# A two-layer mixer network with a mixture of experts on one core: first up product of the feed-forward in two other banks, last block turned inside a product, last down product by column halves, and stages before it reordered

## The diff under test

The pieces of the diff, by stage:

- Start: the first turns of `x` stand ahead of the turns of the small rows; seven row loads go to SyncE's queue; the weight loads wait for no small load; the gains are loaded on SyncE's queue behind the second and third slab instead of on ScalarE's.
- Layer 0: norms and rotations of the heads go from VectorE to GpSimd (`norm_heads`, `rope`), VectorE keeping the scales (`head_scales`); the turns of the memory input stand inside products; the search for the best keys stands between the last products, but for its last two parts.
- Layer 1: the two halves of the compressed branch are taken one after the other; its mask is applied to the scale and not to the probabilities.
- Feed-forward: the first up product writes two of the banks `G`, the first turn stands within the second up product, the last turn within the last but one down product, and the last down product goes by column halves, with the residual sum of each half behind it. The last block's split values have tiles of their own.
- Experts: the weights of the first group's slots are gathered behind the second up product.

```diff
+        def up_bank(b, j, c):
+            return G[2 * (L[b.l]["mo"][0].index % 2) + c] if isinstance(j, int) and j == 0 else TB[c]
...
             for n, s in enumerate(plan.loads):
-                if n == 0:
-                    sp.wait_ge(flag("rows_in"), 16 * 16)
-                    sp.wait_ge(flag("positions_in"), 16)
+                if n == 2:
+                    for n_, name in enumerate(("dsa_q_norm", "dsa_k_norm", "moba_q_norm", "moba_k_norm", "nsa_q_norm",
+                                               "nsa_kcmp_norm", "nsa_ksel_norm", "nsa_kwin_norm")):
+                        load(gains[:, n_, :], a[name].broadcast_to([P, DH]), "gains_in")
+                if n == 3:
+                    for l in range(2):
+                        load(mem_q_gain[:, l, :], a["mem_q_norm"][l:l + 1, :].broadcast_to([P, P]), "more_gains_in")
+                        load(mem_k_gain[:, l, :], a["mem_k_norm"][l:l + 1, :].broadcast_to([P, P]), "more_gains_in")
+                    load(pos_rows[:, 0:DH], a["nsa_cmp_pos_k"][0], "more_gains_in")
+                    load(pos_rows[:, DH:P], a["nsa_cmp_pos_v"][0], "more_gains_in")
+                    load(w2[:, 0, :], a["nsa_cmp_w2_k"][0], "more_gains_in")
+                    load(w2[:, 1, :], a["nsa_cmp_w2_v"][0], "more_gains_in")
                 if n == 1:
                     sp.dma_start(MEMIN, a["mem"][0].rearrange("(c p) n -> p c n", p=P)).then_inc(flag("mem_in"), 16)
                 if isinstance(s, Experts):
@@ -708,7 +730,7 @@
             step(pool.memset(cmp_keep[:, :, :], 1.0))
             for c in range(C):
...
+            def norm_heads(v, first, gs):
+                n = v.shape[2]
+                r = s_y[:, first:first + C * n].rearrange("p (c h) -> p c h", c=C).unsqueeze(3).broadcast_to([P, C, n, DH])
+                step(pool.tensor_tensor(v, v, r, ALU.mult))
+                for u_, g in gs:
+                    m = u_.shape[2]
+                    ins = pool.tensor_tensor(u_, u_, gains[:, g, :].unsqueeze(1).unsqueeze(1).broadcast_to([P, C, m, DH]), ALU.mult)
+                step(ins)
+                return rope(v, ROPET)
+            va, vq, vk = heads(Z0, AQ, 9, DH), heads(Z0, BQ, 8, DH), heads(Z0, BK, 8, DH)
+            pool.wait_ge(flag("gains_in"), 16 * 8)
+            pool.wait_ge(flag("rotation"), 1)
+            pool.wait_ge(slab_act, L[0]["in"][1].done_act)
+            pool.wait_ge(slab_dve, L[0]["in"][1].done_dve)
+            step(rope(heads(Z0, IQ, 9, 32), ROPET, 4))
+            for n in range(4):
+                pool.tensor_copy(COPIES[:, :, 32 * n:32 * n + 32], Z0[:, :, IK:IW])
+            pool.wait_ge(flag("head_scales"), 1)
+            step(norm_heads(va, 0, [(va[:, :, 0:8, :], N_AQ), (va[:, :, 8:9, :], N_AK)]))
+            for n in range(2):
+                ins = pool.tensor_copy(COPIES[:, :, P + DH * n:P + DH * n + DH], Z0[:, :, AK:AV])
+            ins.then_inc(flag("qk_ready0"), 1)
+            for n, v, first, g in ((1, vq, 20, N_BQ), (2, vk, 36, N_BK)):
+                pool.wait_ge(flag("head_scales"), n + 1)
+                norm_heads(v, first, [(v, g)]).then_inc(flag("qk_ready0"), 1)
+                pool.wait_ge(flag("qk_ready0"), n + 1)
             scale_probs(items0(), L[0]["heads"])
             scale_probs(items_mem(0), L[0]["mheads"])
@@ -911,18 +962,18 @@
                         act.activation(ahi[:, 2 * k:2 * k + 2, :], G[k][:, :].rearrange("p (k t) -> p k t", k=2),
...
+            act.wait_ge(flag("cols_ready"), 1)
+            for part in range(2):
+                to_t(L[0]["hturn"], range(2 * part, 2 * part + 2), gain_of(G_MIX[0]), ahi)
+                split_to(part + 1)
             act.wait_ge(flag("x_in"), 16)
-            squares(x, "x")
-            act.wait_ge(flag("cols_ready"), 1)
-            to_t(L[0]["hturn"], range(4), gain_of(G_MIX[0]), ahi)
+            squares(x, "mix0")
             split_to(RING)
...
+            def head_scales(sq, n, tag, first, more=0):
+                dve.wait_ge(flag("head_squares_" + tag), 1)
+                step(dve.tensor_reduce(s_mean[:, first:first + C * n].rearrange("p (c h) -> p c h", c=C), sq, AX, ALU.add))
+                rsqrt(C * n + more, DH, first)
+                dve.sem_inc(flag("head_scales"), 1)
...
-                    head_norm([(SQK, vk, [(vk, gains[:, N_BK, :])])], DH, "bk")
-                    split_to(in_[4].end + RING)
-                    rope(vk, HALF, ROPET)
-                    dve.sem_inc(flag("qk_ready0"), 1)
+                    head_scales(SQK, 8, "bk", 36)
+                    to_t(mem_turn[1], range(2), gain_of(G_SRC[1]), ahi, alo)
+                    split_to(M[0]["kv"][0].end + 1)
+                    to_t(mem_turn[1], range(2, 4), gain_of(G_SRC[1]), ahi, alo)
                     kv = M[0]["kv"] + M[1]["kv"]
                     dsts = (memk_rows[0], memv[0], memk_rows[1], memv[1])
                     product(kv[0:1], lambda s_, c: dsts[0][:, c, :], scale=mem_scale)
-                    turns(s["qturn"], 8, lambda b: feat[:, 512 * b:512 * b + 512])
+                    def best_keys(t):
+                        c, part = t // 4, t % 4
+                        nk = P * (c + 1)
+                        sc = dsa_bias[:, c, 0:nk]
+                        if part == 0:
+                            step(dve.tensor_tensor(sc, sc, causal[:, c, 0:nk], ALU.add))
+                        for _ in range(TOPK // 32):
+                            step(dve.max(best8, sc))
+                            step(dve.match_replace(out=sc, in_to_replace=best8, in_values=sc, imm_value=TAKEN))
+                        if part == 3:
+                            step(dve.tensor_scalar(sc, sc, TAKEN, NEG, ALU.not_equal, ALU.mult))
+                            step(dve.tensor_tensor(sc, sc, causal[:, c, 0:nk], ALU.add))
...
+                        if n == 2:
+                            best_keys(0)
...
+                    for t in range(1, 6):
+                        best_keys(t)
+                    product(kv[3:4], lambda s_, c: dsts[3][:, c, :], scale=mem_scale, ahead=0)
+                    def last_keys(t):
+                        if t in (4, 6):
+                            best_keys(t // 2 + 4)
+                        if t == 18:
+                            split_to(kv[3].end + 1)
+                    attention(items0(), s["heads"], (2, 3, 0, 1), between=last_keys)
...
+                    compressed_max(0)
                     def compressed(t):
+                        if t == 0:
+                            compressed_max(1)
                         if t in (1, 3):
-                            c = t // 2
-                            cp4 = by_head(CP[c])
-                            keep = cmp_keep[:, c, :].unsqueeze(1).broadcast_to([P, 16, 32])
-                            dve.wait_ge(flag("cmp_exp"), c + 1)
-                            step(dve.tensor_tensor(cp4, cp4, keep, ALU.mult))
-                            step(dve.tensor_reduce(s_t[:, 0:16], cp4, AX, ALU.add))
-                            step(dve.tensor_scalar(s_t[:, 0:16], s_t[:, 0:16], TINY, None, ALU.max))
-                            step(dve.reciprocal(s_u[:, 0:16], s_t[:, 0:16]))
-                            gate = GATE[:, c, :].rearrange("p (h b) -> p h b", b=3)[:, :, 0]
-                            step(dve.tensor_tensor(s_u[:, 0:16], s_u[:, 0:16], gate, ALU.mult))
-                            dve.tensor_tensor(cp4, cp4, s_u[:, 0:16].unsqueeze(2).broadcast_to([P, 16, 32]), ALU.mult
-                                              ).then_inc(flag("cmp_prob"), 1)
-                        if t == 3:
+                            compressed_prob(t // 2)
+                        if t == 34:
+                            split_to(s["vg"][-1].end + 1)
+                    def second_turn(t):
+                        if t == 4:
                             turns(s["cmpturn2"], 1, lambda b: CPT[1])
-                        if t in (6, 10):
-                            split_to(s["vg"][-1].end + (t - 2) // 4)
-                    attention(items1(), s["heads"], (2, 3, 0, 1), True, between=compressed)
+                    attention(items1(), s["heads"], (2, 3, 0, 1), True, between=compressed, ahead=second_turn)
...
-                dve.wait_ge(unit_used, b.base + 3 * b.n)
                 for n in range(2):
+                    dve.wait_ge(unit_used, b.base + 3 * b.n) if n else dve.wait_ge(flag(f"ff_summed{l}"), 1)
                     for c in range(C):
                         xs = x[:, c, 512 * n:512 * n + 512]
...
-                if not static or b.start + j >= 1:
+                if not static or (b.start + j >= 1 and j != 1):
                     pe.wait_ge(ff_silu, b.start + j)
                 for half_ in range(2):
                     unit_ready(u0 + half_)
                     if between and half_:
                         emptied(b.left + 4)
+                    if static and j == 1 and half_:
+                        ff_turn(b, 0)
```

(97 more changed lines are left out.)

190 lines of the change are left out of this document (81 added, 109 removed).

## What the kernel has to compute

```python
h = rms_norm(x, norm_mix[i])
if i % 2 == 0:   # layer 0: indexed top-64 attention and block attention
    x = x + dsa_moba_mixer(h, ...)   # h @ ab_w_in (2472 columns), norms, partial rope,
                                     # index scores, top-k, attention, @ ab_w_out
else:            # layer 1: compressed, selected and window branches
    x = x + nsa_mixer(h, ...)
x = x + memory_cross_attention(rms_norm(x, norm_mem[i]), rms_norm(mem, norm_mem_src[i]), ...)
x = x + swiglu(rms_norm(x, norm_ffn[i]), ffn_w_in[i], ffn_w_out[i])

def swiglu(h, w_in, w_out):          # D_FF = 2816
    g, u = split(h @ w_in)
    return (silu(g) * u) @ w_out
```

## Where the time went without the edit

| | |
|---|---|
| median of 3 runs | 1497.77 us (1497.38 to 1505.5) |
| profiled execution | 1506.49 us, its span 1504.7 us |
| TensorE matmul busy | 1354.2 us (90%), 6747 matmuls |
| VectorE busy | 1048.9 us (70%) |
| ScalarE busy | 749.8 us (50%) |
| GpSimd busy | 118.6 us (8%) |
| chain that ended last | TensorE 77%, VectorE 13%, ScalarE 4%, issue 3%, DMA 2% |
| moved | 278.14 MB, mean 185 GB/s |

### Its profile

The page is one execution under the profiler, slowest core; times in us unless marked ns, Lnnn a source line. Parts: engine busy times, 40 slices in busy tenths (PEclk is TensorE's granted clock), DMA queues, the critical chain, the costliest instruction groups (busy, mean ns, idle before and its releaser), DMA issues.

```text
span 1504.7 us, 18279 instructions
## 1 busy us (share of the span) xinstructions
PE 1354.2 (90%) x6747; PEld 1112.8 (74%) x6747; DVE 1048.9 (70%) x1655; ACT 749.8 (50%) x914; POOL 118.6 (8%) x210
## 2 busy tenths in 40 slices
PE   5879687999998987888999988996969999999995
PEld 4667476788886865677888867885758888888884
DVE  5785757655555676576555548867578898989895
ACT  4344434444334446454344333364347676766773
POOL 0000301000000234211000000230110000000000
PEclk9989699999999978999999999998979999999998
DMA  6444013465555311134565554453739899999990
GB/s 226 147 166 138 17 60 125 167 190 180 189 194 140 117 57 43 29 98 140 196 195 184 180 159 140 169 169 113 279 98 347 318 356 326 352 329 351 323 358 29
DMA packets 123509, 278.14 MB, mean 185 GB/s; under 512 B 15254, under 2 KB 68652, under 8 KB 108076
## 3 DMA queue, kind: packets, MB, share of 16 engines
q1 hardware_dynamic: 121168, 276.51, 53.7%
q10 hardware_dynamic: 2268, 0.65, 0.2%
HBM read 276.09 MB, written 1.05 MB: 184 GB/s over the span
## 4 chain that ended last, share of the span: by engine, by line
PE 77%; DVE 13%; ACT 4%; issue 3%; DMA 2%; ACTq 1%; POOL 0%; DVEq 0%; SPq 0%
PE bank L2060 22%; PE bank L2062 22%; PE bank L2061 22%; DVE t_wlo L1257 2%; DMA t_raw<-in_ab_w_in 2%; PE bank L2500 1%; PE bank L2161 1%; PE bank L2151 1%; PE bank L2176 1%; PE bank L2134 1%; ACT t_whi L805 1%; DVE t_z L1416 1%; PE bank L2125 1%; PE bank L2240 1%; PE bank L2209 1%
## 5 line engine op out<-in xcount | busy, mean ns | idle before, releaser
L1257 DVE TENSOR_TENSOR t_wlo<-t_raw,t_whi 128x2048 fp32r<-128x2048 f32 (+3 forms) x144 | 316.2, 2205 | 153.2 <-ACT t_whi L805 151.9
L2060 PE MATMUL bank<-t_whi,t_ahi 128*128 128x512 f32 (+3 forms) x832 | 330.2, 397 | 28.7 <-DVE t_wlo L1257 10.9
L805 ACT ACTIVATE t_whi<-t_raw 128x2048 fp32r<-128x2048 f32 (+3 forms) x144 | 263.6, 1840 | 148.5 <-PE bank L2062 133.2
L2060 PE MATMUL bank<-t_whi,t_bhi 128*128 128x512 f32 (+1 forms) x800 | 314.5, 393 | 15.4 <-DVE t_z L1948 6.4
L2061 PE MATMUL bank<-t_wlo,t_ahi 128*128 128x512 f32 (+3 forms) x832 | 325.2, 391 | 0.0
L2062 PE MATMUL bank<-t_whi,t_alo 128*128 128x512 f32 (+3 forms) x832 | 324.7, 390 | 0.0
L2062 PE MATMUL bank<-t_whi,t_blo 128*128 128x512 f32 (+1 forms) x800 | 308.5, 386 | 0.0
L2061 PE MATMUL bank<-t_wlo,t_bhi 128*128 128x512 f32 (+1 forms) x800 | 308.0, 385 | 0.0
L2060 PEld LDWEIGHTS bank<-t_whi,t_ahi 128*128 128x128 f32 x832 | 159.4, 192 | 65.4 <-issue 24.3
L2060 PEld LDWEIGHTS bank<-t_whi,t_bhi 128*128 128x128 f32 x800 | 152.7, 191 | 47.3 <-issue 16.3
L2062 PEld LDWEIGHTS bank<-t_whi,t_alo 128*128 128x128 f32 x832 | 159.2, 191 | 32.2
(11 more groups left out here) (374 smaller groups left out, 1364.4 us busy)
## 6 DMA issues: line engine op xcount, KB each, us to landing
t_raw<-in_ffn_w_in SPq DMA_DIRECT2D x88, 512.0 KB, 4.6
t_raw<-in_ffn_w_out SPq DMA_DIRECT2D x22, 1024.0 KB, 4.9
t_raw<-in_w_in SPq DMA_DIRECT2D x18, 1024.0 KB, 5.1
t_raw<-in_exp_w_up SPq DMA_DIRECT2D x18, 1024.0 KB, 6.9
t_raw<-in_exp_w_down SPq DMA_DIRECT2D x18, 1024.0 KB, 6.7
t_raw<-in_exp_w_gate SPq DMA_DIRECT2D x15, 1024.0 KB, 6.9
t_memo<-in_exp_w_gate SPq DMA_DIRECT2D x13, 1024.0 KB, 7.1
t_feat<-in_exp_w_up SPq DMA_DIRECT2D x13, 1024.0 KB, 7.5
```

The source lines that it names most:

```text
L805: act.activation(whi[slot][:, 0:n], raw[slot][:, 0:n], ACT.Copy).then_inc(hi_done, 1)
L1257: dve.tensor_tensor(wlo[slot][:, 0:n], raw[slot][:, 0:n], whi[slot][:, 0:n].bitcast(F32), ALU.subtract).then_inc(lo_done, 1)
L2060: pe.matmul(dst, lhi, rhi_, start=start, stop=False)
```

## Expected

TensorE was taken to bound the kernel, 1354.2 of 1504.7 us. Gains of 15 + 4 + 11 + 8 + 4 = 42 us, less 6 given back, took 1497.8 to 1462 us, range 1446 to 1479.

## Timing with the edit

New time over old: 0.974, so faster.

| | before | after |
|---|---|---|
| median | 1497.72 us (1497.38 to 1505.5, 4 runs) | 1460.44 us (1458.57 to 1462.99, 4 runs) |
| ratio | | 0.974 (0.9705 to 0.9775) |
| profiled execution, its span | 1506.49, 1504.7 us | 1459.83, 1458.1 us |

The kernel is 37.3 us faster by the medians. The two profiled executions stand 46.6 us apart, because the one before ran 8.8 us above its median, with a granted clock of 0.948 (0.955 to 0.957 in the executions under 1498 us whose clock is known): what follows is found by stage, and a stage's gain may hold some of that clock.

A forecast was written before the change was run, and what follows sets the result against it.

The forecast's parts named there:

- Layer 0's inputs: Layer 0's input products: norms and rotations to GpSimd, memory turns inside products; 12 us of idle and 3 of clock.
- the start: Window 0:25, 15.1 us idle: row loads on two queues, weights not waiting for rows, first split ahead of squares; 4 us.
- Layer 0's attention: Window 150:200: six of eight parts of the top-k search move into the products before; 8 us of idle, 3 of clock.
- Feed-forward: Both feed-forwards: waits for first turn (4.9 us), residual sum (2.8) and last turn (estimated the same), some clock; 8 us.
- The compressed branch and the router's weights: Layer 1's compressed branch and the router's weights, taken together as a gain of 4 us.
- Giving back 6 us: Loss of 6 us: VectorE splits weights beside the moved search, and 16 gain loads join the weight queue.
- The way to a slower kernel: Layer 0: GpSimd's norms and rotations, estimated 22 us in series, come late, delaying logits, search and attention; could end at 1508 us.

## Afterwards

### Why the prediction was right in its time, and where its terms were not

The cause of the outcome: TensorE bounds the kernel, and the change takes away places where it stood still, or ran at the lower of its two clocks (1.2 and 2.4 GHz; a weight matmul of 0.39 us then takes 0.63), mostly because VectorE's order of work held it. 29.6 of the 46.6 us that the profiled executions differ lie in layer 0 up to its attention's end (22.6 up to the first scores, 7.0 in the attention), 11.0 in layer 1's attention stage, 11.6 in the two feed-forwards and 0.8 right behind the first of them, and the third block gives 6.4 back. By the medians it is 37.3 us, to 1460.44; forecast were 36, to 1462.

That the two lie 1.6 us apart is in part luck. The gains forecast were 42 us and those of the two traces make 53; the trace of the kernel before is one of its slower executions (1506.5 us, median 1497.7), and of the single terms some were too small and some too large.

**Layer 0's inputs, 15 us forecast (12 idle, 3 clock), and 4 for the start.** Measured 19.0 and 3.5. Of the 19.0 us TensorE's idle time is 15.0 (16.6 before, 1.5 after), and the rest is matmuls at a clock of 1.00 instead of 0.94. The idle time of 13.6 us between 50 and 100 us fell to 1.5, the 12 that were forecast. The reason forecast was that VectorE did norms and rotations between the weight splits. That was right and incomplete. With norms and rotations back on VectorE alone the kernel took 1471.9 us (11.5 more), with the turns of the memory input alone back between the products 1472.6 us (12.2 more). In both TensorE waited for the split values of the memory input (8.8 and 8.9 us), which VectorE makes behind other work, and for weight splits 0.4 us or less. The 5.8 us that it waited for weight splits between 50 and 100 us before came back with neither part alone. One thing that may have a share in them was not undone in any run: ScalarE waited 3.1 and 3.4 us for weights to arrive before, up to 43 us, and for none after. Two changes that lie on one chain must not be priced one by one and added.

**Layer 0's attention, 11 us forecast (8 idle, 3 clock).** Six of eight parts of VectorE's search for the best keys moved ahead of the attention, and the scores were to wait less. Measured were 7.0 us by the traces: 1.0 idle and 6.0 of matmuls at a clock of 0.94 instead of 0.75. This step of the forecast failed in its idle term. It took the 20.2 us that the scores waited for VectorE as the search's, and 9.7 of them stood in layer 1's attention, where none of this search runs. In layer 0 the wait fell from 10.5 to 5.5 us, and a new wait of 3.3 us for a weight split stands in the output product behind the attention. That the search was the cause is shown: with it alone put back the kernel took 1471.7 us (11.3 more), and the stage was 12.5 us longer, 4.0 of them idle and 8.5 by the granted clock, 0.72 with the search and 0.94 without. That VectorE had room for the search in the products before it proved right: there TensorE is busy for all of the time from 100 to 125 us.

**Feed-forward, 8 us forecast.** Measured 5.0 and 6.6 us in the traces, 9.2 us by the medians with this part alone undone. Three waits go in each layer: 2.4 us ahead of the first hidden turn, 1.4 behind the last, and 1.2 of the 1.4 for the residual sum. They make 4.8 us a layer; the second layer's further 1.6 us came with the clock (0.991 before, 1.000 after). The waits that the forecast named (4.9, 2.8 and an estimated 2.8 us, for both layers) were right to within half a microsecond each, but they sum to 10.5, and it took 8 for all of it and the clock: this term was too small by its own numbers.

**The compressed branch and the router's weights, 4 us forecast.** The forecast took layer 1's compressed branch in halves and the later gather of the first experts' weights as two small gains. This is the other step that failed, in both parts, and they partly cancel to 5.6 us: 11.0 us gained in layer 1's attention stage, 5.4 lost at the first expert. The prediction left out the two weight splits that the change takes out of layer 1's attention loop; with them alone put back the scores wait 8.3 us for VectorE instead of 2.4, and the stage is 5.7 us longer (the median only 2.1 us, within the spread). Of the other 5.3 us the shorter waits for the compressed branch (4.3 us before, 1.8 after) are about 2.4, and 3.0 are matmuls at a higher clock; what raised the clock there stays open, as the branch was not undone by itself. And the router's weights were taken for a gain: the gather went behind the second up product, ScalarE copies its result ahead of its next weight split, and so sat idle for 7.66 us instead of 1.55, with that split and the gate function of the first expert behind it, for which TensorE waited 5.0 us. The wait of 4.9 us that stood ahead of the gather didn't go either: 4.3 us of it are now a wait for the next split, which VectorE makes behind the same chain. With that one move undone the kernel took 1452.2 us, the fastest of all, and the stretch from the tokens' ranks to the turn of the first expert's hidden values took its 34.2 us of before again (39.6 with the move).

**Giving back 6 us, to VectorE's load and to 16 gain loads in the weight queue.** Of the gain loads nothing is seen: from behind the start of the first product at 15.9 us to 125 us TensorE waits for no weight split, and its granted clock is 1.00. Of VectorE's load there is the wait of 3.3 us for a weight split behind layer 0's attention, told above. The amount came out right because the third block lost 6.4 us, for another reason.

**The way to a slower kernel, 22 us of GpSimd in series.** The forecast feared that GpSimd's norms and rotations would come too late. GpSimd was busy for 39.9 us of the 47.8 us from 42.35 to 90.1 us, far more than 22. It did no harm: the third group of heads was ready at 90.1 us and turned at 104.3 us. Its price of 628 ns for 256 columns was a mean of two shapes: 32 instructions of 256 columns took 742 ns each and 16 of 128 columns took 401. And it missed that the two engines keep each other out. A GpSimd product of 0.34 us took 2.39 us beside a split, and a split of about 2.2 us took 3.84 us beside a GpSimd product, each ending just behind or a full length behind the other. That agrees with the Trainium skill, "SBUF — State Buffer", section Terms: the port pair that VectorE and GpSimd share is taken as an exclusive lock for a whole instruction, and the loser is blocked rather than slowed. Six GpSimd instructions beside such splits took 17.9 us, where the same forms took 6.4 without one beside them (0.34, 0.45 and 2.35 us each; the 2.35 in the run with the memory turns alone). In sum VectorE's splits of this kind grew only from 316.2 to 320.2 us.

### What to carry to other kernels

Find the value that the bounding engine waits for, and then everything that stands ahead of it in the order of the engine that makes it: moving either the value's work or what is ahead of it may bring most of the gain, and the two need not add up. When a small product is moved later on one engine, look who copies its result and what stands behind that copy; here a copy of 0.17 us held back a weight split and a gate function and cost 5 us. Where the clock is low beside short waits, count more than the waits. Before a total of waits is put to one cause, ask which stages it comes from, and before a mean is used as a price, which shapes it mixes.

### What the runs showed of the hardware that was not expected

- What a wait costs in clock can be more than the wait: with the search put back, layer 0's attention had 5.1 us more of the main wait, 4.0 us more idle time in all, and was 12.5 us longer, at a granted clock of 0.72 instead of 0.94.
- Without any edit to it, that same stage took 54.1 to 57.7 us, at granted clocks of 0.97 to 0.85.
- VectorE and GpSimd, both on SBUF operands, took turns by whole instructions, in both directions (0.34 to 2.39 us, and about 2.2 to 3.84 us).
- Executions of the kernel before fall between 1497.35 and 1511.84 us, those of 0.955 to 0.957 granted clock at 1497.4 to 1500.1, those of 0.948 at 1506.1 to 1511.8. Differences under about 5 us had to be read from the same stage of two traces. In a stage with hardly any idle time that is safe to 0.1 us (a feed-forward of 189.06 and 189.03 us); the attention of layer 0 and the third block moved by several us with no edit in them.
